# Summing the second expert table's rows four tokens at a time on TensorE

## What was changed

`expert_sums` now waits for four second-table rows, issues their four matmuls for the first half of the columns, one per column group, then the four for the second half, and frees each row's buffer after its matmul of the second half. The loops count quads instead of pairs; `MOD_EVERY` goes from 6 pairs to 3 quads, so that the modulation stands after the same numbers of rows. The order of the gathers and the nine buffers stay.

```diff
-MOD_EVERY = 6
+MOD_EVERY = 3
...
-                def expert_sums(t, out, pairs):
-
-                    for i in pairs:
-                        both = (2 * i, 2 * i + 1)
-                        src = [wait_row(pe, "v", l, t, p) for p in both]
+                def expert_sums(t, out, quads):
+
+                    for i in quads:
+                        four = range(4 * i, 4 * i + 4)
+                        src = [wait_row(pe, "v", l, t, p) for p in four]
                         for hf in range(2):
-                            for p, r in zip(both, src):
+                            for p, r in zip(four, src):
                                 k = v_token(p)
                                 g = k // 32
                                 last = pe.matmul(out[hf][32 * g:32 * g + 32, :], spread_w[:, 32 * k:32 * k + 32],
                                                  r[:, hf * 512:(hf + 1) * 512], start=k % 32 == 0, stop=k % 32 == 31)
                                 if hf:
                                     row_used(last, "v", l, t, p)
...
-                        expert_sums(t, out, range(LEAD // 2))
+                        expert_sums(t, out, range(LEAD // 4))
...
-                        for i in range(LEAD // 2, PICKS // 2, MOD_EVERY):
-                            expert_sums(t, out, range(i, min(i + MOD_EVERY, PICKS // 2)))
+                        for i in range(LEAD // 4, PICKS // 4, MOD_EVERY):
+                            expert_sums(t, out, range(i, min(i + MOD_EVERY, PICKS // 4)))
...
-                        expert_sums(t, out, range(PICKS // 2))
+                        expert_sums(t, out, range(PICKS // 4))
```

## The program it belongs to

```python
def peer_ffn(h, wq, keys, u, v):
    ...
    experts = (e1 * PEER_NKEYS + e2).reshape(N, PEER_HEADS * PEER_TOPK)
    gate = jax.nn.softmax(best, axis=-1).reshape(N, PEER_HEADS * PEER_TOPK).astype(h.dtype)
    nb = N // PEER_BLOCK

    def one(args):
        xb, eb, gb = args
        a = jax.nn.gelu(jnp.einsum('nkd,nd->nk', u[eb], xb), approximate=False)
        return jnp.einsum('nk,nkd->nd', gb * a, v[eb])
```

## The kernel as it stood

| What | Before |
|---|---|
| time, median of 3 runs | 3971.05 us (3964.77 to 3979.99) |
| profiled execution: its own time / its span | 3954.49 us / 3952.7 us |
| TensorE matmul busy | 2633.9 us (67%) |
| VectorE busy | 1802.1 us (46%) |
| GpSimd busy | 1772.1 us (45%) |
| HBM read | 992.33 MB |
| matmuls of the second table's sums (L936) | 3072 records, 920.3 us busy |
| gathers of each table (L1768) | 768, 817.7 and 820.2 us busy |
| chain that ended last, by engine | PE 44%, POOL 24%, DMA 18%, issue 9% |

### Profiler output for the unedited kernel

One profiled execution on the slowest core, in us unless ns is written; L12 is line 12 of the kernel. 1 busy time (PEld: TensorE's weight loads), 2 busy tenths in 40 slices (PEclk: granted clock), 3 DMA queues, 4 the chain that ended last, 5 costly groups with the idle time before them and its releaser, 6 DMA issues.

```text
span 3952.7 us, 27478 instructions
## 1 busy us (share of the span) xinstructions
PE 2633.9 (67%) x9264; PEld 1165.4 (29%) x9264; DVE 1802.1 (46%) x4118; ACT 328.7 (8%) x690; POOL 1772.1 (45%) x1601
## 2 busy tenths in 40 slices
PE   8999899997055634552669989999703553455266
PEld 1454555582011101110114546555700110110011
DVE  0223334276873358446113233333899346834610
ACT  0022211010000000000001122110100000000000
POOL 0100100006676577777751001000377777777775
PEclk9989999997587767765899899999957765776589
DMA  6421121429999999999982211323399999999998
GB/s 231 166 91 64 43 91 69 176 72 387 408 343 359 350 335 376 371 362 364 384 328 86 86 64 43 112 96 128 135 409 364 342 354 364 344 359 354 365 385 341
DMA packets 321338, 998.23 MB, mean 253 GB/s; under 512 B 34984, under 2 KB 41128, under 8 KB 321200
## 3 DMA queue, kind: packets, MB, share of 16 engines
q0 software_dynamic: 222144, 807.77, 54.0%
q1 hardware_dynamic: 98960, 188.60, 13.3%
q10 hardware_dynamic: 96, 0.10, 0.0%
HBM read 992.33 MB, written 4.04 MB: 252 GB/s over the span
## 4 chain that ended last, share of the span: by engine, by line
PE 44%; POOL 24%; DMA 18%; issue 9%; DVE 3%; ACT 1%; SPq 0%; DVEq 0%; ACTq 0%; PEldq 0%; POOLq 0%
POOL arena L1768 23%; DMA arena<-in_peer_v,work 14%; PE bank L643 12%; PE bank L655 7%; PE bank L936 7%; PE bank L661 4%; PE bank L612 3%; DMA arena<-in_peer_u,states 3%; PE bank L851 2%; PE bank L918 2%; PE bank L601 2%; PE bank L879 1%; POOL small L1720 1%; PE bank L693 1%; DMA ring<-in_w_branch 1%
## 5 line engine op out<-in xcount | busy, mean ns | idle before, releaser
L936 PE MATMUL bank<-arena 128*32 128x512 f32 x3072 | 920.3, 752 | 619.0 <-DMA arena<-in_peer_v,work 614.3
L1687 DVE CUSTOM_DVE_ANT_0 arena<-arena 128x1024 f32<-128x1024 f32 x768 | 941.1, 1226 | 687.8 <-DMA arena<-in_peer_u,states 672.9
L1768 POOL DMA_INDIRECT arena<-in_peer_u,states x768 | 817.7, 1065 | 482.1 <-issue 205.0
L1768 POOL DMA_INDIRECT arena<-in_peer_v,work x768 | 820.2, 1068 | 275.4 <-issue 215.4
L1720 POOL TENSOR_TENSOR small<-small,cst 128x16 f32<-128x16 f32 x42 | 122.1, 2907 | 1207.1 <-DVEq L1226 1207.1
L936 PEld LDWEIGHTS bank<-arena 128*32 128x32 f32 x3072 | 197.6, 125 | 1323.0 <-issue 1322.8
L643 PE MATMUL bank<-ring,hT 128*128 128x512 f32 (+2 forms) x1152 | 466.9, 563 | 1.8 <-issue 1.8
L601 PE MATMUL bank<-cst,states 128*128 128x128 f32 x6 | 2.8, 475 | 549.1 <-DVEq L1703 549.1
L655 PE MATMUL bank<-hT,ring 128*128 128x384 f32 x1024 | 340.8, 487 | 0.0
L643 PEld LDWEIGHTS bank<-ring,hT 128*128 128x128 f32 x1152 | 219.3, 202 | 220.2 <-issue 217.3
L655 PEld LDWEIGHTS bank<-hT,ring 128*128 128x128 f32 x1024 | 194.0, 191 | 134.2 <-issue 6.2
(11 more groups left out here) (208 smaller groups left out, 2131.4 us busy)
## 6 DMA issues: line engine op xcount, KB each, us to landing
ring<-in_w_in SPq DMA_DIRECT2D x36, 2048.0 KB, 7.6
ring<-in_w_mod SPq DMA_DIRECT2D x24, 2048.0 KB, 8.3
ring<-in_w_branch SPq DMA_DIRECT2D x8, 2048.0 KB, 7.9
arena<-in_peer_u,states POOLq DMA_INDIRECT x768, 6.3
arena<-in_peer_v,work POOLq DMA_INDIRECT x768, 6.5
ring<-in_w_out SPq DMA_DIRECT2D x4, 2048.0 KB, 8.1
ring<-in_peer_wq SPq DMA_DIRECT2D x4, 2048.0 KB, 10.3
arena<-in_peer_wq SPq DMA_DIRECT2D x4, 2048.0 KB, 18.6
```

The costliest lines, as they stand in the source:

```text
L936: last = pe.matmul(out[hf][32 * g:32 * g + 32, :], spread_w[:, 32 * k:32 * k + 32], r[:, hf * 512:(hf + 1) * 512], start=k % 32 == 0, stop ...
L1687: row_used(v.tensor_tensor_reduce(out=r, in0=r, in1=h2[:, t, :], scale=1.0, scalar=0.0, op0=ALU.mult, op1=ALU.add, accum_out=act_a[:, k:k ...
L1768: g.indirect_dma_start(row[m % ROWS], None, flat[kind], bass.IndirectOffsetOnAxis(ap=at, axis=0))\
```

## On the chip

Run time went up by 11.5%.

The changed kernel takes 4424.4 us (median of 10 runs, 4415.99 to 4435.77) against 3969.06 us before (median of 10 runs): a ratio of 1.1155, 95% interval 1.1134 to 1.1175. It is slower by 11.5%.

The account below looks back on a forecast made before the run. Bound: the loop of TensorE's four-row sums, GpSimd's issues into freed buffers and a landing. About 190 us in alternating rows plus 30 where second-table rows come alone, on 3969.06 us, gave 4190 us, range 4080 to 4300.

Parts of the forecast that it names:

- A round of alternating rows: Both tables' rows alternating: eight rows take about 15 us, 3 more than before; over 60 rounds about 190 us.
- the landing: Last gather's time from issue to arrival, on which the next sums wait: estimated 5 us instead of 6.05, the queue being emptier.
- The 20 rounds beside the modulation: 20 of the 80 alternating rounds: the longer wait hides the modulation's matmuls, so they lose little.
- Second-table rows alone: Where second-table rows come alone: eight rows take 9.7 to 11.2 us instead of 10.24; over 56 rounds say 30 us.
- TensorE's halved work: TensorE's sums, four column groups at once: the halved work saves nothing that the end waits for.
- The way to the other side: Alternating rows: landing only 3 us in an empty queue, sums at high clock; round 11.4 us, time about 3950; faster 0.04.

## Looking back

### Why the prediction was wrong in size

The main cause of the measured outcome is the one forecast: four rows of the second table (a quad, where it was a pair) are held until the fourth has landed and been summed, and in nine buffers used in turn the gathers that bring the next four must wait for that. In the changed kernel with 17 buffers in the second layer alone, 160 alternating rows took 328.9 us in the first layer, with nine buffers, and 204.6 in the second, in one and the same execution and at the same TensorE clock (0.54 and 0.55). And the second layer's gathers, which took 1339.6 us with quads against 1101.8 with pairs in nine buffers, took 1014.9 against 1020.9 in 17: the whole loss goes with the buffers. The direction was right; the size, 220 us forecast (4190 us) against 455 measured (4424.4), was less than half. Of the 235 us that the forecast lacked, about 97 lie in the alternating rows outside the modulation (matmuls of the next layer that run between the sums), 57 in those beside it, 62 where second-table rows come alone, and 20 in the first-table rows just behind the alternating ones.

- *A round of alternating rows (from one quad's sums to the next quad's, eight rows of both tables) would take about 15 us, 3 more than before.* It took 16.4 to 16.6, or 4.8 more per round outside the modulation: (101.6 + 91.6 + 93.8) / 60. The mis-sized term is the landing: "the queue is emptier by then, so I estimate 5 us instead of 6.05". The chain of waits shows 6.1 to 6.5 us for the gather on which the next sums wait, at a DMA share of 0.72. The queue is indeed emptier for the first gather of a burst, which was in use 4.1 us after its issue; but the gather that the sums wait for is the sixth. The burst is issued at a gather per 1.25 us or so, while its first rows came at one per 2.0 us, so a backlog had built up again by then. Within the three alternating stretches outside the modulation a round had on average 3.6 us of sums (3.4 in the forecast), 6.8 up to the issue of the last gather (6.55) and 6.3 from there to the next sums (5), so 1.3 of the 1.8 us are the landing's. The forecast also took 3.1 us per round where its own terms give 3.35 (14.95 less 11.6), which is 15 us less in all. Outside the modulation the loss was 287 us where 190 were forecast.
- *The 20 rounds beside the modulation would lose little.* They lost 57 us. The modulation did vanish in the longer wait: that stretch took 16.4 us per eight rows, no more than those without it. But it had taken only 13.5 before, and the sum never set the new round against this length.
- *Second-table rows alone would take 9.7 to 11.2 us per eight, 30 us more in all.* The last tile's took 12.4 to 12.7, and together with the 48 rows ahead of each alternating stretch the loss was 92.5 us (65.4 + 27.1). The landing was again 5.9 to 6.6 us on the chain and not 5, and the sums of the quads there took 3.2 to 3.6 us, at and above the upper end of the 1.9 to 3.4 allowed for, where a pair took 1.91: TensorE, which summed for 91 of 199 us instead of 118 of 169, had a granted clock of 0.71 and not 0.93. In this loop the sums are on the path, so their length counts.
- *The rest was put at nothing.* The first table's last 48 rows lost 19.8 us more: the third of these gathers stood 5.1 to 7.1 us until a quad was summed, where it had stood 0.7 at most.
- *TensorE's halved work would save nothing that the end waits for.* Right: a quad of 16 records took 3.6 us, as long as a pair of 8 at the low clock. With 17 buffers, where the sums hold up nothing, the layer's gathers took the same with quads as with pairs (above).
- *The way to the other side (3 us in an empty queue, sums at the high clock).* Neither held: the shortest landing that the changed kernel's trace tells is 4.0 us, and the clock fell to 0.55 in the alternating rows.

So the landing is the step that failed most: 1.3 us longer than forecast in each of 60 rounds, by an estimate 78 of the 97 us lacking there, and on the path of the rows alone too. The share of each stretch is measured; what the landing alone adds was read from the trace and not tried by itself.

### What to carry to other kernels

When work is batched on a consumer, count how many buffers of the ring lie between the first and the last item of a batch and how many issues must follow its release: the round is sums + issues + the landing of the last one. A consumer that did twice the work in the same time did not help here, where a batch spanned seven of nine buffers. Take the landing from the trace as it stands; here a pause of the queue shortened it for the first two gathers of a burst only. If buffers are the limit, more of them (a weight ring idle at that time), or an order that puts a batch's items side by side, give back what batching cost: all of it with 17 buffers in the layer that had them, 283 of the 455 us with the gathers in fours (4141.3 us). More buffers served the smaller batch too, 2.1% below the time before the change (interval 1.6 to 2.6%).

### What the runs showed of the hardware

- A gather of 512 KB landed later the further back it stood in a burst, although GpSimd issued one per 1.25 us, about the pace at which rows came in the full stretches (1.28 us). In one round of the changed kernel the first, third and fifth gather of a burst were in use 4.1, 5.7 and 6.4 us after their issue, at 3938.14, 3942.22 and 3945.38. With one other row between each two, the rows came at 2.0 us each at first, then 1.6. Over the alternating stretches outside the modulation, the six gathers behind the sums landed 4.2, 5.3, 6.0, 6.3, 6.4 and 6.1 us after their issue (medians by place, from the landings in the trace of the changed kernel). The Trainium skill, "DMA: Bandwidth & Descriptors", section "Anatomy of one DMA — SWDGE (gpsimd) path", fits one transfer as 2.0 us plus its bytes over 436e3, an estimate of 3.2 us for 512 KB; even the fastest gather that the changed kernel's trace tells took longer, 4.0 us to its landing.
- The column groups of TensorE don't wait for one another in the order of issue: with two pairs issued one behind the other, all 16 records took 3.66 us, as in the order of four groups (3.64), and 1.94 us at the high clock (1.92). The Trainium skill, "TensorEngine Tiling (Array Packing)", section "Key Properties", says that tiles operate independently; the trace of that kernel agrees.
- In the second layer's last tile the granted clock is 0.93 with pairs and 0.71 with quads. The quad whose sums took 1.92 us ran at a clock of 1.00 and the one that took 3.64 us at 0.50, the two levels of 2.4 and 1.2 GHz. TensorE had been idle for 1.92 us ahead of the first and 4.94 us ahead of the second.
